# Stick-breaking attention: the later sums as two rounded products of 384 columns on a split softplus

**Profiler page.** How to read it: one execution, slowest core, us unless ns; L and a number is a source line. 1 busy time by engine, 2 the same in 40 slices (tenths; PEclk the granted TensorE clock), 3 DMA queues, 4 the chain that set the end, 5 groups by cost and what they waited for, 6 DMA issues and landing times.

```text
span 2643.0 us, 43666 instructions
## 1 busy us (share of the span) xinstructions
PE 2347.0 (89%) x17618; PEld 2262.8 (86%) x17618; DVE 1683.5 (64%) x1918; ACT 1183.4 (45%) x1688; POOL 486.6 (18%) x615
## 2 busy tenths in 40 slices
PE   3999999999999949999659999948997899877998
PEld 2999978999999949998549998938997899756997
DVE  6667654767767566776765765735766675664553
ACT  1544454544544545444424544214543554454543
POOL 0111000210111030110150205950211120021110
PEclk6999998999999979998858998978998999888999
DMA  8789762978878616984353774302774477222552
GB/s 302 247 275 318 265 210 70 333 265 299 292 263 286 215 40 224 317 283 161 112 191 96 262 269 143 123 0 89 256 263 157 132 244 255 77 96 64 172 181 77
DMA packets 292525, 523.88 MB, mean 198 GB/s; under 512 B 9318, under 2 KB 184849, under 8 KB 292369
## 3 DMA queue, kind: packets, MB, share of 16 engines
q1 hardware_dynamic: 262417, 358.07, 40.9%
q0 software_dynamic: 29952, 163.59, 17.4%
HBM read 520.57 MB, written 1.05 MB: 197 GB/s over the span
## 4 chain that ended last, share of the span: by engine, by line
PE 82%; DVE 7%; issue 3%; POOL 3%; ACT 2%; DMA 2%; DVEq 0%; ACTq 0%; POOLq 0%
PE bk L1192 11%; PE bk L1193 11%; PE bk L1194 11%; PE bk L1100 10%; PE bk L1101 10%; PE bk L1102 10%; PE bk L1243 4%; PE bk L1153 3%; POOL diag L680 2%; DMA mod_raw<-in_ada_w 2%; PE bk L1173 1%; PE bk L1174 1%; PE bk L1175 1%; PE bk L1411 1%; DVE mod_acc L1556 1%
## 5 line engine op out<-in xcount | busy, mean ns | idle before, releaser
L1537 DVE TENSOR_TENSOR w_lo<-raw,w_hi 128x1024 fp32r<-128x1024 f32 (+5 forms) x720 | 835.1, 1186 | 663.6 <-ACT w_hi L738 663.2
L738 ACT ACTIVATE w_hi<-raw 128x1024 fp32r<-128x1024 f32 (+5 forms) x720 | 686.0, 977 | 780.2 <-PE bk L1102 412.7
L1192 PE MATMUL bk<-a_hi,w_hi 128*128 128x256 f32 x2336 | 666.9, 285 | 4.8 <-DVE a_lo L1609 4.8
L1193 PE MATMUL bk<-a_lo,w_hi 128*128 128x256 f32 x2336 | 665.4, 285 | 0.0
L1194 PE MATMUL bk<-a_hi,w_lo 128*128 128x256 f32 x2336 | 665.1, 285 | 0.0
L1100 PE MATMUL bk<-hid_hi,w_hi 128*128 128x256 f32 x1664 | 465.7, 280 | 0.0
L1102 PE MATMUL bk<-hid_hi,w_lo 128*128 128x256 f32 x1664 | 465.6, 280 | 0.0
L1101 PE MATMUL bk<-hid_lo,w_hi 128*128 128x256 f32 x1664 | 465.6, 280 | 0.0
L1192 PEld LDWEIGHTS bk<-a_hi,w_hi 128*128 128x128 f32 x2336 | 452.0, 194 | 5.7 <-issue 4.5
L1193 PEld LDWEIGHTS bk<-a_lo,w_hi 128*128 128x128 f32 x2336 | 452.2, 194 | 0.0
L1194 PEld LDWEIGHTS bk<-a_hi,w_lo 128*128 128x128 f32 x2336 | 451.8, 193 | 0.0
(11 more groups left out here) (317 smaller groups left out, 3372.0 us busy)
## 6 DMA issues: line engine op xcount, KB each, us to landing
raw<-in_ffn_w SPq DMA_DIRECT2D x128, 1024.0 KB, 5.5
mod_raw<-in_ada_w POOLq DMA_DIRECT2D x128, 768.0 KB, 6.0
raw<-in_ffn_w_gu SPq DMA_DIRECT2D x88, 1024.0 KB, 7.3
mod_raw<-in_mod_w POOLq DMA_DIRECT2D x80, 768.0 KB, 6.7
raw<-in_ffn_w_down SPq DMA_DIRECT2D x40, 1024.0 KB, 7.0
first_mod<-in_mod_w SPq DMA_DIRECT2D x16, 768.0 KB, 6.6
raw<-in_sb_w_qkv SPq DMA_DIRECT2D x12, 1024.0 KB, 5.6
raw<-in_conv_w_pw SPq DMA_DIRECT2D x12, 1024.0 KB, 5.5
```

The lines of the kernel that those rows point to most:

```text
L738: ins = act.activation(o(w_hi[:, p % OPS, :]), r(raw[:, c % RAWS, :]), ACT.Copy)
L1192: pe.matmul(o, wh, a_hi[:, f, :], start=(f == 0), stop=False)
L1193: pe.matmul(o, wh, a_lo[:, f, :], start=False, stop=False)
L1537: ins = dve.tensor_tensor(o(w_lo[:, p % OPS, :]), r(raw[:, c % RAWS, :]), o(w_hi[:, p % OPS, :].bitcast(F32)), ALU.subtract)
```

**Old kernel.**

| what | value |
|---|---|
| median of three runs | 2647.67 us (2639.14 to 2648.65) |
| profiled execution, its own time | 2644.67 us |
| its span | 2643.0 us |
| mean granted clock of TensorE | 0.917 |
| busy: TensorE, DVE, ScalarE, GpSimd | 89%, 64%, 45%, 18% |
| later sums, L1477 to L1479 | 96 records, 12.0 + 7.0 + 6.9 us |
| softplus on DVE, L1929 | 8 of 953 ns |
| TensorE's longest wait for it | 2.2 us, once |

**Computes.**

```
for blk in range(S // Q_BLOCK):                      # two blocks of 128 queries
    z = einsum('bhqd,bhkd->bhqk', q[t0:L], k[:L])    # scores
    mask = s_idx[None, :] < t_idx[:, None]
    log_keep = where(mask, log_sigmoid(-z), 0.0)
    later = cumsum(log_keep, axis=3, reverse=True) - log_keep
    w = where(mask, exp(log_sigmoid(z) + later), 0.0)
    outs.append(einsum('bhqk,bhkd->bhqd', w, v[:L]))
```

**Modification.** The softplus now goes to `sb_l` in place. DVE then makes a rounded copy `sb_hi` of it (fp32r, a cast) and the rest `sb_lo` (a subtraction, rounded to fp32r), and only the latter sets `sp_ready`. The new semaphore `sh_ready` orders the three on DVE. TensorE forms the later sums from fp32r operands: for `sb_hi` and for `sb_lo` one product with `tri_r` over all 384 columns and one with `mone_r` over the 128 columns of the later keys. `tri_r` and `mone_r` are rounded copies that ScalarE makes beside `ident_r`. `sb_hi` has two buffers, so DVE waits for the later sums of pair m - 2 from the third turn on; `sb_lo` takes the place of `sb_s` in SBUF.

```diff
@@ -172,9 +172,11 @@
         rows, xin, rrow, pos_i, pos_f, turns_i, rs = (v[n] for n in ("rows", "xin", "rrow", "pos_i", "pos_f", "turns_i", "rs"))
         v = place([("qk", [P, 2 * KD, S], F32), ("vt", [P, 2, D], F32), ("sb_l", [P, 6, 384], F32),
                    ("sb_s", [P, 6, 384], F32), ("sb_w", [P, 6, 384], F32), ("sb_m", [P, 384], F32),
-                   ("sb_mr", [P, 384], F32R), ("ident_r", [P, P], F32R)])
-        qk, vt, sb_l, sb_s, sb_w, sb_m, sb_mr, ident_r = (
-            v[n] for n in ("qk", "vt", "sb_l", "sb_s", "sb_w", "sb_m", "sb_mr", "ident_r"))
+                   ("sb_mr", [P, 384], F32R), ("ident_r", [P, P], F32R), ("tri_r", [P, P], F32R), ("mone_r", [P, P], F32R),
+                   ("sb_hi", [P, 4, 384], F32R)])
+        qk, vt, sb_l, sb_s, sb_w, sb_m, sb_mr, ident_r, tri_r, mone_r, sb_hi = (
+            v[n] for n in ("qk", "vt", "sb_l", "sb_s", "sb_w", "sb_m", "sb_mr", "ident_r", "tri_r", "mone_r", "sb_hi"))
+        sb_lo = place([("under_lo", [P, 2 * KD * S + 2 * D + 6 * 384], F32), ("sb_lo", [P, 6, 384], F32R)])["sb_lo"]
 
         def z_banks(m):
             return bk[:, 2 * (m % 3):2 * (m % 3) + 2, 0:384]
@@ -246,6 +248,7 @@
         hid_ready = sem("hid_ready")
 
         later_made = sem("later_made")
+        sh_ready = sem("sh_ready")
         mask_ready = sem("mask_ready")
         z_done = sem("z_done")
 
@@ -1005,6 +1008,8 @@
                         if b == 2:
                             act.wait_ge(later_made, 1)
                             act.activation(ident_r[:, :], ident[:, :], ACT.Copy)
+                            act.activation(tri_r[:, :], tri[:, :], ACT.Copy)
+                            act.activation(mone_r[:, :], mone[:, :], ACT.Copy)
                             act.activation(sb_mr[:, :], sb_m[:, :], ACT.Copy).then_inc(mask_ready, 1)
                     for b in range(2):
                         pieces(p + 20 + 4 * b, p + 24 + 4 * b)
@@ -1473,11 +1478,11 @@
                         if 1 <= m <= HEADS // 2:
                             pe.wait_ge(sp_ready, m)
                             for e in range(2):
-                                o, s = z_banks(m - 1)[:, e, :], two(sb_s, m - 1)[:, e, :]
-                                pe.matmul(o[:, 0:S], tri[:, :], s[:, 0:S], start=False, stop=True, skip_group_check=True)
-                                pe.matmul(o[:, P:S], mone[:, :], s[:, S:384], start=False, stop=True, skip_group_check=True)
-                                ins = pe.matmul(o[:, S:384], tri[:, :], s[:, S:384], start=False, stop=True,
-                                                skip_group_check=True)
+                                o = z_banks(m - 1)[:, e, :]
+                                for s in (sb_hi[:, 2 * ((m - 1) % 2) + e, :], two(sb_lo, m - 1)[:, e, :]):
+                                    pe.matmul(o, tri_r[:, :], s, start=False, stop=True, skip_group_check=True)
+                                    ins = pe.matmul(o[:, P:S], mone_r[:, :], s[:, S:384], start=False, stop=True,
+                                                    skip_group_check=True)
                             ins.then_inc(suf_done, 1)
                         if m >= 2:
                             for e in range(2):
@@ -1923,11 +1928,16 @@
                     for m in range(HEADS // 2 + 3):
                         heads_out(2 * (m - 3), 6)
                         if m < HEADS // 2:
-                            if m >= 3:
-                                dve.wait_ge(suf_done, m - 2)
+                            if m >= 2:
+                                dve.wait_ge(suf_done, m - 1)
                             dve.wait_ge(l_ready, m + 1)
-                            dve.scalar_tensor_tensor(out=two(sb_s, m), in0=z_banks(m), scalar=0.0, in1=two(sb_l, m),
-                                                     op0=ALU.max, op1=ALU.add).then_inc(sp_ready, 1)
+                            dve.scalar_tensor_tensor(out=two(sb_l, m), in0=z_banks(m), scalar=0.0, in1=two(sb_l, m),
+                                                     op0=ALU.max, op1=ALU.add).then_inc(sh_ready, 1)
+                            hi = sb_hi[:, 2 * (m % 2):2 * (m % 2) + 2, :]
+                            dve.wait_ge(sh_ready, 2 * m + 1)
+                            dve.tensor_copy(hi, two(sb_l, m)).then_inc(sh_ready, 1)
+                            dve.wait_ge(sh_ready, 2 * m + 2)
+                            dve.tensor_tensor(two(sb_lo, m), two(sb_l, m), hi.bitcast(F32), ALU.subtract).then_inc(sp_ready, 1)
                             if m < 6:
                                 mod_add(st["groups"][0], 5 + m // 2, m % 2)
                     pieces(p + 28, p + 31)
```

**Estimate beforehand.** Kernel bound by TensorE's matmuls, this stage nearly balanced with the ACT-DVE chain. Start -0.5, three low pairs at 2.6, three at 0.3, end 0: +8.2 us, giving 2652.9, plus 3.0 to the runs' median: 2656 us, range 2645 to 2665.

**After the run.** The kernel needs nearly the same time, 0.44% more.

The changed kernel took 2653.51 us in the median of 20 runs (2646.14 to 2662.20), the kernel before 2644.01 (2635.47 to 2648.65, 20 runs). The ratio is 1.0044, with a 95% interval of 1.0033 to 1.0054: slower by 0.44%, about 11.6 us (the two medians lie 9.5 apart), under the 0.5% that was named as the bound of "the same". The prediction was 2656 (range 2645 to 2665), with the same as the likeliest class.

The account below looks back on a forecast made before the run.

Parts of the forecast that it names:

- the slack of 0.27 us: Steady pairs of the stage: softplus handed over at 386.27 us, needed by TensorE at 386.58; 1.64 us of chain would be added.
- Rival 2: Attention stage: DVE's additions are hidden and only the later sums count; gain 6.9 us, 2641 us; chance 7%.
- three of six pairs at the lower level: Steady part of the stage: three pairs at half clock, each 2.6 us more; the ends are none and all.
- rival 3: Attention stage: clock never comes up, decided once five of six pairs are low; +15 us, 2664 us; chance 17%.
- the later sums: TensorE, per pair: from 1.95 to about 1.15 us at full clock, from 3.46 to about 1.9 at half.
- My own sign of being wrong on the products: TensorE's rounded products of the later sums: wrong if columns cost more than 0.45 ns at the full clock.
- the start: Stage start to end of first later sums: softplus later by 1.64 us, sums 1.9 instead of 3.31; gain 0.5.
- the period at the upper level: Steady pairs at full clock: 5.5 us instead of 5.20, 0.3 more each; 5.4 or 5.8 with the cast's ends.
- loop A: Two-pair loop: TensorE's work 4.40 us, 4.93 to the softplus's hand-over, 1.64 added; 10.97 for two, 5.5 for one.
- theory 1: In the stage, added DVE latency is exposed and the clock falls; two forms, 1a and 1b.
- 1b: In the stage, the clock is low because TensorE idles ahead of the later sums.
- 1a: In the stage, the clock is low because work over the full array shrinks.

Follow-up runs that it names:

- e1: Changed kernel with the old fp32 later sums on TensorE, still waiting for DVE's cast and subtraction: ratio 1.0052 to the kernel before, stage 62.7 us.
- e9: e8 without its unused products (rounded part first, softplus first, PSUM banks in another turn): ratio 1.0002 to the kernel before.
- e4: Changed kernel with DVE's softplus, cast and subtraction moved ahead of a_lo of pair m - 3: ratio 1.0034 to the kernel before, stage 59.7 us.
- e7: Kernel before with its PSUM bank pairs in another turn, so the first scores start earlier: ratio 0.9997, stage 50.5 us.
- e6: Kernel before with DVE's softplus of pair m moved ahead of a_lo of pair m - 3: ratio 0.9994, stage 47.5 us.
- e2: Changed kernel without cast and subtraction; softplus writes its rounded result, which TensorE uses in place of both parts: ratio 1.0013 to the kernel before, stage 48.9 us.
- e3: Changed kernel with nine unused rounded products of 256 columns ahead of each wait for later sums: ratio 1.0031 to the kernel before, stage 55.9 us.
- e5: e4 with TensorE's wait in two steps, rounded-part products after the cast, the rest after the subtraction: ratio 1.0008 to the kernel before, stage 48.5 us.
- e8: e5 with the bank turn of e7 and sixteen unused products ahead of first and last later sums: ratio 0.9979 to the kernel before, stage 45.8 us.
- e10: Kernel before with all of e8 except the split, so later sums stay fp32: ratio 0.9985, stage 48.17 us.

**Why the prediction was right, and where its terms were off.**

**Right: the place and the balance.** The stage lost 12.7 us in the profiles, and the slack of 0.27 us was what mattered. DVE's additions measured 0.560 (0.60 taken) and 0.959 (0.96), the chain 1.59 with the hand-overs (1.64). Rival 2, in which they are hidden, is excluded by e1.

**Right, and the largest term: the clock.** Without it the sum was +1.3; the measured +11.6 lies beyond that. How much of it was a choice and not worked out: I took three of six pairs at the lower level, the middle between none and all. In the two profiles, both of the longest executions, the lower level lasted without a break from the start of the stage to 385.7 and 392.8 us, returned once in the steady part, and held again for the last pairs. That is near rival 3, but the clock did come up, so its own condition was not met. For a usual execution, with some 25 us less at the lower level, three pairs may be near; no profile shows it.

**Luck in the number.** 2656 lies 2.5 us from 2653.51 because two errors oppose each other. The base of 2647.67, a median of three, was 3.7 above the 2644.01 of 20 executions, and the change was put at +8.2 where the ratio says +11.6. One sum was slightly off as well: two to four low pairs give +5.9 to +10.5 by the terms stated, not +5.6 to +10.8.

**Mis-sized: the later sums.** Forecast 1.15 us at the upper level and 1.9 at the lower, measured 1.37 and 2.32. Rounded products of 384 and 128 columns one after the other take 0.29 and 0.54 us, where columns alone give 0.23 and 0.42. I had named this as the cost that no row showed, and bounded it at 0.2 for a pair at the upper level, where it came to 0.22; at the lower it is 0.4. My own sign of being wrong on the products, more than 0.45 ns a column at the full clock, was met: 0.29 us for 512 columns is 0.57. A low pair therefore costs 8.2 us (4.4 of scores, 2.3, 1.5 of value products), not 7.8, and 3.0 more than 5.20.

**Mis-sized: the start.** I expected -0.5 up to the end of the first later sums. They ended at 369.97, 11.8 us after the start of the stage, against 11.5 before: +0.3. I had also priced the scores of pair 2 at the upper level, where before they ran. Here they ran at the lower, another 2 us. The end, put at zero, gave 0.4 back.

**Mis-sized: the period at the upper level.** The one distance that lies wholly at the upper level, 395.20 to 401.58, is 6.4 us and not 5.5. TensorE's wait is not spread evenly: it was 0.44, 0.16 and 1.77 us for three pairs in a row. Over two pairs loop A comes out: twice 4.62 of work (1.37 + 0.81 + 2.44) and 0.16 + 1.77 of waits are 11.2 us, an estimate of 5.6 for one. I forecast seven or eight waits; there were five, 5.9 us.

**Cause of the low clock: a gap begins it, and TensorE leaves it late.** Neither form of theory 1 is enough. 1b alone can't explain 370 to 385 us, nor 358 to 375 in e9, nor e4 from 356.8 to 390.9 us (one wait of 0.84 in it), with TensorE busy and the clock low. 1a alone can't explain e1, which has every column of before, some 27 us at the lower level and the same loss as the change; nor e9, where the same products hold 1.00 for 20 us. My reading that the scores kept the clock down was also incomplete: in e7 and e9, whose first scores follow the projection without a gap, they ran at 1.00.

In every profiled stage the clock falls in a gap of TensorE or within 1.6 us behind one. What differs is how long the first stretch at 0.50 then lasts. With fp32 later sums it was 10 and 7 us in the kernel before, 7 in e6, 3 in e7 and 17 in e1. With rounded ones it was 14 in e2, e3 and e5, 20 in e9, 34 in e4, 27 and 34 in the changed kernel. These are single profiles (two each of the kernel before and the changed one), so the order is suggested and not shown; e2's mean clock over twelve executions (0.9158 against 0.9183) points the same way. e8 and e10, which put products over the whole array into the gaps, show no fall in the stage at all. They fill the gap and add such products in one, so the two are not told apart.

The Trainium skill's sentence ("TensorE: Matmul & The Clock Gate", section "What's actually happening") that activity releases the throttle agrees with e3 and e8, and the busy stretches at 0.50 show that being busy by the profile is not the same as that activity. How the chip weighs the two was not measured, and stays open.

**What to carry to other kernels.**

Where a chain over three engines is in balance with TensorE, taking columns off TensorE gained nothing here until the chain was shorter too: look at how late the operand is (here 0.27 us) before paying DVE to make it cheaper. Price such a change at both levels of the clock, since less work of TensorE and a gap ahead of it can together cost several times what the columns save (here 11.6 us lost, and 2.4 gained once the clock held). If the clock is the loss, a few unused products where TensorE idles are a cheap cure to try. Splitting a wait in two, so that the first product starts on the first part of the operand, took the waits out of the steady part here. And profile more than one execution: the two profiles of the changed kernel happened to be its slowest.

**What was not expected of the hardware.**

- TensorE busy for 15 us on end (370 to 385 us, changed kernel) and for 17 us (358 to 375, e9) at a granted clock of 0.50, and the same loop at 1.00 for 20 us (376 to 396, e9).
- A rounded product of 128 columns behind one of 384, each with its own weights: 0.54 us for the two at the lower level and 0.29 at the upper, 0.12 and 0.06 more than their columns.
- 32 unused products of 256 columns made a kernel faster: 53.4 to 45.8 us of stage and 1.0002 to 0.9979 as ratios (e9, e8; one profile of each, in different rounds).
- A cast of 128x768 from fp32 to fp32r on DVE took 0.560 us, one of 512 columns 0.427: 0.52 ns per further column, half of the subtraction's 1.06 (0.958 for 768 columns, 0.687 for 512).
